# Second mixer: the gate columns projected in one stage, the convolution stage written out unit by unit

**Profile.** The page is one execution under the profiler, slowest core; times in us unless marked ns, Lnnn a source line. Parts: engine busy times, 40 slices in busy tenths (PEclk is TensorE's granted clock), DMA queues, the critical chain, the costliest instruction groups (busy, mean ns, idle before and its releaser), DMA issues. The chain is left out here.

```text
span 5696.4 us, 72772 instructions
## 1 busy us (share of the span) xinstructions
PE 4210.3 (74%) x28150; PEld 3200.0 (56%) x28150; DVE 2027.6 (36%) x2807; ACT 1285.2 (23%) x2320; POOL 838.1 (15%) x695
## 2 busy tenths in 40 slices
PE   6697999484758888872989788838879970546993
PEld 1697776384623433462789766614468870444662
DVE  1311443515145555524111244152245547331112
ACT  0111334210023332321101122151144433101111
POOL 0000000000013332320000111000054535101001
PEclk9798555596879998986999899957989995758996
DMA  5221000323110000014222221234432224258994
GB/s 204 87 91 58 16 18 10 116 89 114 48 22 3 2 3 2 1 52 150 75 101 85 77 64 48 81 110 100 111 81 66 67 81 157 78 193 283 328 317 166
DMA packets 359290, 534.93 MB, mean 94 GB/s; under 512 B 88165, under 2 KB 255717, under 8 KB 357781
## 3 DMA queue, kind: packets, MB, share of 16 engines
q1 hardware_dynamic: 349194, 497.70, 27.3%
q0 software_dynamic: 7568, 25.70, 1.2%
q10 hardware_dynamic: 2304, 8.39, 0.4%
HBM read 385.60 MB, written 146.06 MB: 93 GB/s over the span
## 5 line engine op out<-in xcount | busy, mean ns | idle before, releaser
L444 PE MATMUL in_ps_p<-in_wh,h 128*128 128x352 f32 (+1 forms) x1536 | 354.7, 318 | 27.0 <-DVE in_wl L458 27.0
L444 PE MATMUL out_ps_p<-out_wh,m 128*128 128x256 f32 (+1 forms) x1408 | 291.9, 306 | 59.7 <-DVE out_wl L458 59.7
L1334 ACT ACTIVATE lq_p<-lq_ps_s 128x512 f32<-128x512 f32 x320 | 189.5, 595 | 462.6 <-PE lq_ps_s L1270 461.5
L444 PE MATMUL rest__ps_p<-rest__wh,h 128*128 128x388 f32 x1024 | 266.4, 341 | 20.4 <-DVE rest__wl L458 20.4
L444 PEld LDWEIGHTS in_ps_p<-in_wh,h 128*128 128x128 f32 x1536 | 264.7, 192 | 27.6 <-issue 15.6
L444 PEld LDWEIGHTS out_ps_p<-out_wh,m 128*128 128x128 f32 x1408 | 232.0, 195 | 71.6 <-issue 42.6
L1533 PE MATMUL cg_ps_p<-h,cg_wh 128*128 128x512 f32 x768 | 249.6, 407 | 14.1 <-POOL cg_wl L1512 14.1
L2869 PE MATMUL ex_ps_g<-ex_wgu,ex_xt 128*128 128x256 f32 x1024 | 234.2, 388 | 27.0 <-DVE ex_xt L2920 13.7
L444 PE MATMUL in_ps_p<-in_wl,h 128*128 128x352 f32 (+1 forms) x768 | 242.6, 316 | 0.0
L2869 PEld LDWEIGHTS ex_ps_g<-ex_wgu,ex_xt 128*128 128x128 f32 x1024 | 195.5, 193 | 60.5 <-DVE ex_xt L2920 19.3
L1439 POOL TENSOR_TENSOR lq_acc<-lq_acc,lq_p 128x512 f32<-128x512 f32 x128 | 163.6, 1278 | 396.9 <-ACT lq_p L1334 396.8
(11 more groups left out here) (559 smaller groups left out, 9053.5 us busy)
## 6 DMA issues: line engine op xcount, KB each, us to landing
ex_wgu<-in_moe_w_gate_dram SPq DMA_DIRECT2D x32, 1024.0 KB, 8.3
ex_wgu<-in_moe_w_up_dram SPq DMA_DIRECT2D x32, 1024.0 KB, 10.6
ex_wd<-in_moe_w_down_dram SPq DMA_DIRECT2D x32, 1024.0 KB, 8.8
ada_w<-in_w_ada_dram SPq DMA_DIRECT2D x12, 2048.0 KB
yb<-ex_y SPq DMA_DIRECT2D x32, 512.0 KB, 6.5
p<-in_o SPq DMA_DIRECT2D x8, 1760.0 KB, 6.8
...
```

What stands on the lines that cost most here:

```text
L444: mm = te.matmul(ps[n % NB][:, 0:cw], a, b, start=n_ == 0, stop=n_ == len(todo) - 1)
L1334: act.activation(pt[e][t % NBUF][:], ps[e][t % 2][:], ACT.Exp, scale=scale).then_inc(exp_s, 1)
```

**Starting point.**

| what | us |
|---|---|
| median of 3 runs | 5686.19 |
| the 3 runs | 5683.51, 5686.19, 5847.92 |
| the profiled execution, its own time | 5698.23 |
| its span in the trace | 5696.4 |

**Task.**

```python
proj = h @ w_in
(gq, gk, gv, gr, glr_f, glr_b, dq, dk, dv, dz, dab, m_a, m_b) = jnp.split(proj, points, axis=-1)
o   = gla_chunked(q, k, v, la_f) + rev(gla_chunked(rev(q), rev(k), rev(v), rev(la_b)))
o_a = from_heads(rms_norm_2(o, gla_norm_w)) * jax.nn.silu(gr)
qkv = jax.nn.silu(centred_depthwise_conv(jnp.concatenate([dq, dk, dv], axis=-1), conv_w))
...
o_b = from_heads(rms_norm_2(o, gdn_norm_w)) * jax.nn.silu(dz)
mixed = jax.nn.sigmoid(m_a) * o_a + jax.nn.sigmoid(m_b) * o_b
return mixed @ w_out
```

**Patch.**

`gate_gemm` takes the place of the stages `gvr_` and `rest_`. It has a list of 10 pieces of 512 columns: 2 of `gv`, then for each branch and each half of its columns a piece of its gate (`gr` or `dz`) and a piece of its merge gate (`m_a` or `m_b`). A gate piece is evicted with silu and multiplied by the norm's weight on GpSimd; a merge piece is evicted with sigmoid, and VectorE multiplies the waiting gate piece by it in place; the product is stored as one array a branch (`gate_a`, `gate_b`). Weights come in halves of 4 contraction blocks, each half loaded, rounded and subtracted by itself. It uses 8 PSUM banks. Nothing is looped.

`conv_gemm` is written out over its 24 units. A unit's silu stands ahead of the next unit's eviction on ScalarE. The middle tap is applied by ScalarE, by a second read of PSUM with that tap as scale; VectorE has the four side taps. Weights come in halves, rounded and subtracted half by half. `gla_qk_gemm` computes the 32 `dab` columns along with `glr`: 64 columns in its first unit, then one more copy, 8 small transposes, one more copy and a store to `ab`. `join_mix` loads one gate array a branch; the silu, the sigmoid, their product on GpSimd and the multiplication by the norm's weight are gone. The recurrences read `gv` and `ab` instead of columns of `gvr` and `rest`.

```diff
+                def load(c):
+                    for f in Z:
+                        if c:
+                            sp.wait_ge(lo_ok, 2 * (c - 1) + f + 1)
+                        sp.dma_start(wt[f][:], w_v[:, f * HK:(f + 1) * HK, c * BANK:(c + 1) * BANK]).then_inc(w_in[f], 16)
+
+                load(0)
                 sp.dma_start(cr[:], conv_w).then_inc(par, 16)
...
-                    for u in range(s * per, s * per + per):
-                        sp.wait_ge(*act_s.now(it, f"ot{u}"))
-                        sp.dma_start(o_v[:, :, ds((it * U + u) * P, P)], ot[u % 2][:]).then_inc(o_out[u % 2].sem, 16)
-
-                run_ahead(sp, rounds, load, store)
...
+                for c in range(chunks):
+                    for f in Z:
+                        gp.wait_ge(hi_ok, 2 * c + f + 1)
+                        k = slice(f * HK, (f + 1) * HK)
+                        gp.tensor_tensor(wl[c % 2][:, k, :], wt[f][:], wh[c % 2][:, k, :].bitcast(F32), ALU.subtract).then_inc(lo_ok, 1)
 
...
-                            act.wait_ge(*pe.now(it, f"mm{u}"))
-                            act.wait_ge(*(dve.now(it, f"c{taps - 1}_{u - 2}") if u >= 2 else dve.before(it, f"c{taps - 1}_{U - 2 + u}")))
-                            act.activation(xp[u % 2][:, pad:pad + S], ps[u % 2][:].rearrange("p b n -> p (b n)"), ACT.Copy).then_inc(*act_s.did(f"ev{u}"))
-                        if u:
-                            finish(it, u - 1)
+                for u in range(U + 1):
+                    if u:
+                        v = u - 1
+                        act.wait_ge(tap_ok, n_side * (v + 1))
+                        if v >= 2:
+                            act.wait_ge(tr_ok, v - 1)
+                        act.activation(sl[v % 2][:], cv[v % 2][:], ACT.Silu).then_inc(silu_ok, 1)
+                    if u < U:
+                        act.wait_ge(mm_ok, u + 1)
+                        src = ps[u % 2][:].rearrange("p b n -> p (b n)")
+                        act.activation(xp[u % 2][:, pad:pad + S], src, ACT.Copy).then_inc(ev_ok, 1)
+                        if u >= 2:
+                            act.wait_ge(silu_ok, u - 1)
+                        act.activation(cv[u % 2][:], src, ACT.Copy, scale=ct[:, u, pad:pad + 1]).then_inc(mid_ok, 1)
+                    if u:
+                        if v >= 2:
...
+                def high(c, f):
+                    if c < chunks:
+                        ve.wait_ge(w_in[f], 16 * (c + 1))
+                        if c >= 2:
+                            ve.wait_ge(mm_ok, per * (c - 1))
+                        ve.tensor_copy(wh[c % 2][:, f * HK:(f + 1) * HK, :], wt[f][:]).then_inc(hi_ok, 1)
+
+                for f in Z:
+                    high(0, f)
                 ve.wait_ge(cev, 1)
-                with ve.Fori(0, rounds - 1) as it:
-                    one(it, True)
-                one(rounds - 1, False)
-
-
-def gla_qk_gemm(nc, h_t, w, w_lr, out, lr_t):
+                for u in range(U):
+                    b = u % 2
+                    ve.wait_ge(ev_ok, u + 1)
+                    ve.wait_ge(mid_ok, u + 1)
+                    for n, j in enumerate(side):
+                        if n:
+                            ve.wait_ge(tap_ok, n_side * u + n)
+                        ve.scalar_tensor_tensor(cv[b][:], xp[b][:, j:j + S], ct[:, u, j:j + 1], cv[b][:], ALU.mult, ALU.add).then_inc(tap_ok, 1)
...
+def gate_gemm(nc, h_t, values, gates, joins, norms, v_out, g_out):
+
+
+
+    nt, HK, Z = S // P, KT // 2, range(2)
+    plan = [("v", values[:, c * BANK:(c + 1) * BANK], 0, v_out[:, c * BANK:(c + 1) * BANK]) for c in Z]
+    for x in Z:
+        for c in Z:
+            cols = slice(c * BANK, (c + 1) * BANK)
+            plan += [("g", gates[x][:, cols], x, None), ("m", joins[x][:, cols], x, g_out[x][:, cols])]
...
+        wt = [st.sb(f"w{f}", [P, HK, BANK]) for f in Z]
+        wh, wl = ([st.sb(f"{n}{s}", [P, KT, BANK], F32R) for s in Z] for n in ("wh", "wl"))
+        ot = [st.sb(f"o{s}", [P, nt, BANK]) for s in Z]
+        sg = [st.sb(f"sg{s}", [P, BANK]) for s in Z]
+        wr = [st.sb(f"wr{x}", [P, BANK]) for x in Z]
+        ps = [st.ps(f"p{b}", [P, BANK]) for b in range(8)]
+        w_in, o_out = ([st.sem(f"{n}{b}") for b in Z] for n in ("w_in", "o_out"))
...
+                for x in Z:
+                    n = norms[x].shape[0]
+                    for a in range(BANK // n):
+                        sp.dma_start(wr[x][:, a * n:(a + 1) * n], row_of(norms[x])).then_inc(par, 16)
+
+                def load(c):
+                    for f in Z:
+                        if c:
+                            sp.wait_ge(lo_ok, 2 * (c - 1) + f + 1)
+                        sp.dma_start(wt[f][:], plan[c][1].rearrange("(k p) n -> p k n", p=P)[:, f * HK:(f + 1) * HK, :]).then_inc(w_in[f], 16)
+
+                load(0)
+                load(1)
+                for c, (kind, _, x, dst) in enumerate(plan):
+                    if c + 2 < len(plan):
+                        load(c + 2)
...
+                        if kind == "v":
+                            sp.wait_ge(ev_ok, nt * c + (hf + 1) * nt // 2)
+                        else:
+                            sp.wait_ge(mul_ok, nt * m_before[c] + (hf + 1) * nt // 2)
+                        t = slice(hf * nt // 2, (hf + 1) * nt // 2)
+                        sp.dma_start(dst.rearrange("(t p) n -> p t n", p=P)[:, t, :], ot[slot[c] % 2][:, t, :]).then_inc(o_out[slot[c] % 2], 16)
+                for b in Z:
+                    sp.wait_ge(o_out[b], 32 * (outs // 2))
...
+                for c in range(len(plan)):
+                    for i in range(nt):
+                        n = nt * c + i
+                        if n >= 8:
+                            te.wait_ge(ev_ok, n - 7)
+                        for k in range(KT):
+                            if i == 0 and k % HK == 0:
+                                te.wait_ge(lo_ok, 2 * c + k // HK + 1)
+                            for m, (a, b) in enumerate(passes([h_t[:, h, k, i * P:(i + 1) * P].bitcast(F32R) for h in Z],
+                                                              [w_[c % 2][:, k, :] for w_ in (wh, wl)])):
+                                mm = te.matmul(ps[n % 8][:], a, b, start=k == 0 and m == 0, stop=k == KT - 1 and m == 2)
+                        mm.then_inc(mm_ok, 1)
...
+                for c, (kind, _, x, dst) in enumerate(plan):
+                    for i in range(nt):
+                        n = nt * c + i
+                        act.wait_ge(mm_ok, n + 1)
+                        if kind == "m":
+                            m = nt * m_before[c] + i
+                            if m >= 2:
+                                act.wait_ge(mul_ok, m - 1)
+                            act.activation(sg[i % 2][:], ps[n % 8][:], ACT.Sigmoid).then_inc(ev_ok, 1)
+                        else:
+                            if i == 0 and slot[c] >= 2:
+                                act.wait_ge(o_out[slot[c] % 2], 32 * (slot[c] // 2))
+                            act.activation(ot[slot[c] % 2][:, i, :], ps[n % 8][:], ACT.Silu if kind == "g" else ACT.Copy).then_inc(ev_ok, 1)
...
+                gp.wait_ge(par, 16 * sum(BANK // n.shape[0] for n in norms))
+                for c, (kind, _, x, dst) in enumerate(plan):
+                    if kind == "g":
+                        for i in range(nt):
+                            gp.wait_ge(ev_ok, nt * c + i + 1)
+                            o = ot[slot[c] % 2][:, i, :]
+                            gp.tensor_tensor(o, o, wr[x][:], ALU.mult).then_inc(nw_ok, 1)
...
+                def split(c, f):
+                    if c < len(plan):
+                        k = slice(f * HK, (f + 1) * HK)
+                        ve.wait_ge(w_in[f], 16 * (c + 1))
+                        if c >= 2:
+                            ve.wait_ge(mm_ok, nt * (c - 1))
+                        ve.tensor_copy(wh[c % 2][:, k, :], wt[f][:]).then_inc(hi_ok, 1)
+                        ve.wait_ge(hi_ok, 2 * c + f + 1)
+                        ve.tensor_tensor(wl[c % 2][:, k, :], wt[f][:], wh[c % 2][:, k, :].bitcast(F32), ALU.subtract).then_inc(lo_ok, 1)
+
+                for f in Z:
+                    split(0, f)
+                for c, (kind, _, x, dst) in enumerate(plan):
+                    for i in range(nt):
+                        if kind == "m":
+                            ve.wait_ge(ev_ok, nt * c + i + 1)
+                            ve.wait_ge(nw_ok, nt * (g_before[c] - 1) + i + 1)
+                            o = ot[slot[c] % 2][:, i, :]
+                            ve.tensor_tensor(o, o, sg[i % 2][:], ALU.mult).then_inc(mul_ok, 1)
+                        if i in Z:
+                            split(c + 1, i)
...
+                    if u == 1:
+                        te.wait_ge(ab_cp, 1)
+                        for i in range(nt):
```

(60 more changed lines are left out.)

209 lines of the change are left out of this document (101 added, 108 removed).

**Estimate beforehand.** TensorE's matmuls were taken to bound the gate stages, its per-unit wait `cg`, a load-to-transpose chain the join. Gains 37.8 + 84.4 + 68.6 - 3.0 = 187.8 took the median 5686.2 to 5498.4 us, range 5462 to 5552.

**Effect.** Change in run time: -3.4%.

The kernel after took 5494.25, 5503.6, 5668.2 and 5673.45 us, a median of 5585.9. The kernel before took 5700.5 in the same measurement (5683.51 to 5847.92). The ratio is 0.9656, 95% interval 0.9583 to 0.9728, faster by 3.4%, and it leaves out one run of before and two of after that stand 130 to 180 us above the others. The forecast was 5498.4, range 5462 to 5552: the lower two runs of after lie in it, the upper two some 120 us above its end.

A forecast was written before the change was run, and what follows sets the result against it.

The forecast's parts named there:

- unit, head (12.1 against 12.0) and tail (15.3 against 15.6): Convolution stage: 24 units at 11.8 us, 12.0 before the first matmul, 15.6 at the end; 312.6 in all.
- Slack of the silu: Convolution stage: the silu ends 8.8 us after the eviction, the next matmuls at 11.8, leaving 2.6 to 3 to spare.
- the round: Join: the period from one first load to the next falls from 49.48 to 32.6 us.
- the fourth addition: Join: with additions 3.85 us apart, the last of four starts 16.75 after SP's first load, not 20.61.
- Matmuls with slow start: Gate stage: 80 tiles at 5.44 us, 435.2, plus 2.6 for the slow start.
- the head: Gate stage: time to the first matmul, 12.1 us from weight load, norm loads and rounding with subtraction; bounds 8.8 to 15.5.
- six small norm loads ... and 0.5 MB at that rate, 3.3: Gate stage's start: six norm loads ahead of the weights, issues of 0.33 us each plus 0.5 MB at the large-load rate.
- I take 0: Recurrences: reading `gv` and `ab` changes no amount of data, so their time was forecast to change by 0.
- the first rival: New gate and convolution stages: TensorE falls to 1.2 GHz, up to 697 us more, total 6196; chance 0.03.
- The taps': Convolution stage: GpSimd's subtraction holds up VectorE's taps in ten units, 18 us lost, total 5516; chance 0.13.
- the silu's rivals: Convolution stage: reordering leaves the silu on TensorE's path, units stay 14.14, 56 us lost, total 5554; chance 0.06.
- The join's loads: Join: additions stay 5.14 us apart and VectorE operations stay long, 41 us lost, total 5539; chance 0.08.

The follow-up runs named there:

- conv_only: The kernel before with the new `conv_gemm` alone, against the kernel before: 5767.2 us, ratio 1.0158 (1.0135 to 1.0181).

**Why the prediction came out as it did.**

- **Convolution.** The order on ScalarE was the main cause (61.0 us, shown by undoing it), and unit, head (12.1 against 12.0) and tail (15.3 against 15.6) were as worked out. Slack of the silu: 3.1, forecast 2.6 to 3.
- **Join.** Load steps and GpSimd's products were each shown to count; the round was 32.85 against 32.6. Part of that is two small errors against each other: the fourth addition came 17.4 us after the first load (forecast 16.75), and from the first rescale to the transposes there were 8.3 (forecast 8.75).
- **Gate stage.** Matmuls with slow start (437.3 against 437.8) and tail (6.0 against 6.2) were right; the head was mis-sized, 19.3 against 12.1 and outside its bounds of 8.8 to 15.5. The step "six small norm loads ... and 0.5 MB at that rate, 3.3" failed: these 0.5 MB do not flow at the rate of large loads. The transfers of after between 2704 and 2725, in 40 slices:

```profile
GB/s 0 0 0 57 90 60 86 59 88 63 53 42 19 44 44 43 42 38 20 35 33 24 83 196 324 394 410 414 402 410 402 394 320 211 86 12 0 0 0 0
...
gg_wr<-in_gla_norm_w_dram SPq DMA_DIRECT2D x2, 128.0 KB, 4.4
gg_wr<-in_gdn_norm_w_dram SPq DMA_DIRECT2D x4, 64.0 KB, 8.1
```

  For ten microseconds 19 to 90 GB/s flow, then 400. These rows are packets of 1 KB and 512 B a partition (128 and 64 KB over 128), and their size alone does not explain it: earlier in the same trace the loads of `out_w`, in packets of 1 KB too (2.97 MB in 2905 of them), flow at 328 to 389 GB/s but for their first and last slices (1134 to 1146 us, in 40 slices).

```profile
GB/s 355 386 386 389 386 389 382 345 358 345 352 348 341 355 348 345 348 225 27 10 0 0 0 0 0 0 0 92 72 335 328 348 382 389 386 382 389 324 48 20
DMA packets 2953, 2.97 MB, mean 248 GB/s; under 512 B 48, under 2 KB 2953, under 8 KB 2953
```

  The Trainium skill, DMA: Bandwidth & Descriptors, section Specifications, gives 512 B as the smallest transfer at line rate; the trace agrees for `out_w`, and not for the norm rows. What sets the norm rows apart is that all 128 partitions read one row; no run tries that alone. The kernel before had a nearer price: its two norm loads at the join's start, 128 and 64 KB, landed 3.7 and 6.0 us after their issue.
- **Queries and keys.** 3.8 more, forecast 3.
- **The total.** The step that failed is the term that the prediction put at nothing for what lies outside the changed stages, "I take 0" for the recurrences: it held for what they read, but not for the clock that they run at. What the recurrence reads is not the cause, as `conv_only` reads what before read and took 436.5 us there. The recurrence took 285 us in before's profile, 436 in after's and in five others, and 263 to 265 in the remaining seven. A run of after with 263.2 would take 5673.45 - (436.3 - 263.2) = 5500.3, which lies between its lower two runs. From the profiled execution the forecast was 5510.4; the four stages gained 2.4 less than forecast, the untouched work ahead of them, between them and behind them took 9.5 us more in this execution (5.5 of it before the gate stage begins, 2704.79 against 2699.30), and a recurrence that is at the high level from early on gives back 22.0 that the sum didn't have: 5510.4 + 2.4 + 9.5 - 22.0 = 5500.3. So the stages' gains were right by their mechanisms, and that 5498.4 lies within 6 us of the lower two runs is in part luck.
- **The rivals.** TensorE's low level came, in another stage than the first rival named and at a price of 151 to 173 us. The taps' and the silu's rivals were each made to happen, at 22.5 and 61.0 us (priced at 18 and 56). The join's loads still count (14.2 for the fourth), but its VectorE operations did not stay long.

What makes the recurrence rise in one execution and not in another stays open. By their times, after was at the low level in two runs of four, `conv_only` in four of four and before in 11 of 31; whether the change makes it more frequent is not settled by so few.
